# A streaming encoder layer: rounded query and expert-key products prepared ahead on GpSimd, and ScalarE in place of VectorE for the samples' outputs and probabilities

## The chip, the core and the metric
The kernel runs on one core of a Trainium2 chip. Five engines work from instruction streams of their own and wait on each other by semaphores: TensorE (PE; PEld is its weight load), VectorE (DVE), ScalarE (ACT), GpSimd (POOL) and SyncE (SP), which here issues nearly all transfers. The metric is the device time of one execution in microseconds (us), as the median of several runs.

## The reference
One layer over 512 prompt rows and 8 samples of 16 rows, in float32: an input projection, two groups of attention heads (8 FoX heads with a forget bias, 8 MLA heads from a latent), an output projection, and PEER, which for each row chooses 16 of 16,384 single-neuron experts in each of 8 heads.
```python
z = rmsnorm(x, g_mix) @ w_in                      # q | k | v | forget | q-latent | kv-latent | rope key
x = x + concat(fox_attention(z), mla_attention(z)) @ w_o
h = rmsnorm(x, g_ffn)
q = rms_scaled((h @ w_pq).reshape(T, 8, 256))     # 8 heads, two halves of 128
s1, s2 = q[..., :128] @ keys[0], q[..., 128:] @ keys[1]
v1, i1 = top_k(s1, 16);  v2, i2 = top_k(s2, 16)
sv, si = top_k(v1[..., :, None] + v2[..., None, :], 16)
e = i1[si // 16] * 128 + i2[si % 16];  g = softmax(sv)
a = einsum('tkd,td->tk', peer_u[e], h)
x = x + einsum('tk,tkd->td', gelu(a) * g, peer_v[e])
y = rmsnorm(x, g_final)
```
The outputs are y and the new keys, values, forget values and latents.

## The kernel before
The 640 rows are five tiles of 128: group X is tiles 0 to 2 of the prompt (384 rows), group Y is the prompt's last tile and the samples. Everything is written out by hand: each engine has a block (`@block.sync`, `gpsimd`, `scalar`, `tensor`, `vector`), whose instructions run in the order of the code, and every wait is a `wait_ge` on a semaphore. The stages:

- **Start and projections.** x comes in transposed (`hT`), in two halves, and is split into a rounded part `h_hi` (ScalarE, L805) and the rest `h_lo` (VectorE, L1486), as are the weights (`wr_hi` L809, `wr_lo` L1477). float32 products are made of three products of rounded parts (type fp32r): hi x hi, hi x lo, lo x hi (L1100 to L1102).
- **Prompt attention**, 32 steps (`PLAN`). A step is scores on PE, row maxima (L1591) on VectorE, exponentials on ScalarE, inverse and scaling of two probability tiles on VectorE (`normalise`, L1597 and L1600), transposes and products with the values on PE.
- **Output products** (`project_out`, L1269) of tiles 0 to 2, which begin when all four quarters of the output weights (`w_oX`, `wo_loaded`) are in and all eight head pairs are copied (`o_copied`); after each tile the norm on VectorE, and transposes into `h2TX`.
- **Choices of group X with the samples between them**, head by head: query products (L1300, in plain float32), one sample's scores, key scores (L1315), one sample's transposes and values on PE; the sixteen best by MAX8, FIND_INDEX8 and MATCH_REPLACE8 on VectorE (`half_choices`, `pair_choices`), which also scales the sample's probabilities (L1600) and copies its outputs (`copy_out`, L1616 and L1618).
- **Choices of group Y** (`later()`, one list of stages that all engines walk): gate matrices of group X (PE L1347, VectorE L1751 and L1755, ScalarE L960, GpSimd L738), queries and choices of Y, and "ahead" products (L1404, plain float32): group X times the first key block of each of the 16 turns of the loop, twelve among the gates and four after them.
- **The loop** over 128 blocks of 128 experts: dense products for group X in three rounded products each (`hh`, `hl` and `uh`, `ul`; L1451, L1452, L1455, L1433), gathered rows for group Y (GpSimd L707, VectorE L1865, L1886, L1890). It runs from about 794 us to the end.

SyncE's order in the attention is: states out, forget values in (L476, L479), then a wait for the first scores (L514), all four quarters of the output weights (L511), the rows of x for group X (L483), then a wait for the last attention output (L521).

Of the kernel before, what the change touches and what calls it, by code (L numbers as in the profile page):

```python
# [51 lines left out]
TURNS = NTD // PART  # L52
LAST_ORDER = [*range(TD, T), *range(TD)]
AHEAD = TG * GI
BEHIND = 4
IN_LOOP = STEPS - 1

# [44 lines left out]
def peer_step_kernel(nc, t_in, t_out):  # L102
# [4 lines left out]
    with ExitStack() as ctx:  # L107
# [89 lines left out]
        def group(g):  # L197
# [3 lines left out]
            def run(block, skip=0):  # L201
# [13 lines left out]
                tile("x2" + tag, [P, n, D]), tile("h2T" + tag, [P, KD, n * P], at="h2TY" if g else "hl"),  # L215
                [tile(f"wpq{tag}{k}", [P, KD, 2 * P]) for k in range(2)],
# [19 lines left out]
        eidx = tile("eidx", [P, TG * SEL], U32)  # L236

# [21 lines left out]
        ua = [tile(f"ua{k}", [P, KD, P], at=("ub0", "uh0")[k]) for k in range(2)]  # L259
# [5 lines left out]
        ahead = nc.dram_tensor("first_products", [AHEAD, P, NTD], F32, kind="Internal").ap()  # L265
        ps = ctx.enter_context(nc.psum_tensor("ps", [P, 8, 512], F32))
# [5 lines left out]
        xs_loaded, rms_ready, rstd_ready, rdiag_ready, rstd_spread = (  # L272
            sem(n) for n in ("xs_loaded", "rms_ready", "rstd_ready", "rdiag_ready", "rstd_spread"))
# [29 lines left out]
        roots_ready = sem("roots_ready")  # L303
        hh_ready, hl_ready = sem("hh_ready"), sem("hl_ready")
# [21 lines left out]
        ss3_ready, rt4_ready, y_ready, y_stored = (  # L326
            sem(n) for n in ("ss3_ready", "rt4_ready", "y_ready", "y_stored"))
# [23 lines left out]
        def probabilities(n, x):  # L351
            return prob[:, (2 * n + x) % 6] if n < FIRST else probS[:, x]

# [35 lines left out]
        def later():  # L389
# [14 lines left out]
            yield "start", 0  # L404
            yield from gates(2)
# [35 lines left out]
        def _(sp):  # L441
            ld = sp.dma_start
            ld(gm[:], t_in["gm"]).then_inc(first_loaded, 16)
            for n in range(2):
                k = slice(n * KD // 2, (n + 1) * KD // 2)
                ld(hT[:, k], t_in["xT"][:, k]).then_inc(x_loaded[n], 16)
            for n, loaded in enumerate((wr_first, wr_loaded)):
                k = slice(n * KD // 2, (n + 1) * KD // 2)
                ld(wr[:, k], t_in["wr"][:, k]).then_inc(loaded, 16)
# [37 lines left out]


# [25 lines left out]
            sp.wait_ge(s_done, 1)  # L514
            sp.wait_ge(qs_ready, 3)
            sp.wait_ge(ncs_ready, 1)
            load_out_weights(0, range(4))
            load_rows(0)
            ld(gffn[:], t_in["gffn"]).then_inc(gffn_loaded, 16)
# [3 lines left out]
            for h in range(2):  # L523
                load_query_weights(0, h)
# [5 lines left out]
            load_out_weights(1, range(2))  # L530
            for h in range(2, PH):
                sp.wait_ge(pq_done, h - 1)
                load_query_weights(0, h)
                load_keys(h)
                if h > 2:
                    load_values(h - 1)
            sp.wait_ge(pq_done, PH)
# [3 lines left out]

            sp.wait_ge(pv_done, ALL)
            load_rows(1)
            load_query_weights(1, 0)
# [28 lines left out]
            def load_ahead(a):  # L573
                ld(ua[a % 2][:].rearrange("p k e -> p (k e)"), t_in["peer_uT"][STEPS * a]).then_inc(ua_loaded[a % 2], 16)

            load_ahead(0)
            for stage_, x in later():
                if stage_ == "scores" and x + 2 < PH:
                    sp.wait_ge(pq_done, PH + x + 1)
                    load_query_weights(1, x + 2)  # L580
                elif stage_ == "ahead":
                    if x + 1 < AHEAD:
                        if x >= 1:
                            sp.wait_ge(ahead_done, x)
                        load_ahead(x + 1)
                    sp.wait_ge(ahead_copied, x + 1)
                    ld(ahead[x], aout[:]).then_inc(ahead_stored, 16)
                    if x == AHEAD - BEHIND + 1:
# [38 lines left out]
        def _(pool):  # L627
# [88 lines left out]

            pool.wait_ge(o_copied, PAIRS)
# [73 lines left out]
        def _(act):  # L791
# [8 lines left out]

            act.wait_ge(first_loaded, 16)
            for k in range(KD):
                if k % (KD // 2) == 0:
# [1199 lines left out]
```

## Time and profile before
| | us |
|---|---|
| median of 3 runs (1808.37 to 1809.66) | 1809.56 |
| the profiled execution, its own time | 1804.53 |
| its span, first to last instruction | 1802.7 |
| PE busy (95%) | 1714.2 |
| VectorE busy (86%) | 1549.6 |
| GpSimd busy (59%) | 1071.4 |
| ScalarE busy (40%) | 714.6 |

The profile is one execution. Busy times overlap, and PE counts as busy while matmuls are in its pipeline. The span moves 526 MB, 410 GB/s in the loop and far less ahead of it. Shares over the whole span hide that the stages have different limits, so rows of single stages are read below.

### The profile page before, as it was taken

The numbers are of one execution on the slowest core, as the hardware profiler recorded it, in microseconds if no ns is written. First come the engines' busy times: TensorE is split into PE (matmuls) and PEld (weight loads), VectorE is DVE, ScalarE is ACT, GpSimd is POOL, SyncE is SP. The second block draws the span as 40 slices with busy tenths as digits, with TensorE's granted clock in tenths as the row PEclk, the third lists the DMA queues.
The fourth block names the chain that finished last, engine by engine and source line by source line (L and its number), as shares of the span: only waits on it lengthen the run. The fifth ranks groups of instructions, "written<-read, shape, count | busy, mean of one in ns | idle before, by whom it ended". The sixth has DMA issues, their size and how long they took to land.

```text
span 1802.7 us, 27572 instructions
## 1 busy us (share of the span) xinstructions
PE 1714.2 (95%) x8865; PEld 1411.8 (78%) x8865; DVE 1549.6 (86%) x3230; ACT 714.6 (40%) x1189; POOL 1071.4 (59%) x776
## 2 busy tenths in 40 slices
PE   5998989999889999989999999999999999999997
PEld 5884654666477877668988898898889889888986
DVE  3318642499987988979999999999999999999999
ACT  5315640223144434334344334434443433444443
POOL 0004000035464764668887888888888888888883
PEclk9999999999889999999999999999999999999999
DMA  8122112433144546499999999999999999999997
GB/s 326 47 68 98 45 74 103 132 126 112 54 161 150 207 160 209 140 407 413 418 416 418 418 416 418 417 418 417 418 417 416 418 417 418 417 418 418 416 418 300
DMA packets 174412, 526.45 MB, mean 292 GB/s; under 512 B 18672, under 2 KB 56624, under 8 KB 170384
## 3 DMA queue, kind: packets, MB, share of 16 engines
q0 software_dynamic: 73728, 268.47, 36.7%
q1 hardware_dynamic: 75856, 232.05, 33.3%
q10 hardware_dynamic: 24768, 25.17, 4.0%
q8 instruction: 33, 0.54, 0.1%
q14 instruction: 27, 0.22, 0.0%
HBM read 491.63 MB, written 33.98 MB: 292 GB/s over the span
## 4 chain that ended last, share of the span: by engine, by line
DVE 33%; PE 25%; issue 16%; POOL 13%; DMA 6%; ACT 5%; POOLq 1%; DVEq 0%; ACTq 0%; SPq 0%
DVE ubuf L1865 8%; POOL ubuf L707 7%; POOL vbuf L707 6%; DMA ubuf<-in_peer_u,ix 5%; PE ps L1300 4%; DVE x2Y L1886 4%; PE ps L1404 4%; PE ps L1347 3%; DVE ul L1477 3%; DVE x2Y L1890 3%; PE ps L1269 2%; PE ps L1100 2%; PE ps L1102 2%; PE ps L1101 2%; ACT ga L1047 1%
## 5 line engine op out<-in xcount | busy, mean ns | idle before, releaser
L707 POOL DMA_INDIRECT ubuf<-in_peer_u,ix x256 | 430.9, 1683 | 111.1 <-issue 100.3
L707 POOL DMA_INDIRECT vbuf<-in_peer_v,ix x256 | 370.0, 1445 | 78.1 <-issue 78.1
L1865 DVE SCALAR_TENSOR_TENSOR ubuf<-ubuf,h2Y 128x1024 f32<-128x1024 f32 x256 | 303.4, 1223 | 3.4 <-DMA ubuf<-in_peer_u,ix 3.4
L1451 PE MATMUL ps<-hh,uh 128*128 128x384 f32 x896 | 301.1, 336 | 4.3 <-DVE hl L1477 4.3
L1452 PE MATMUL ps<-hl,uh 128*128 128x384 f32 x896 | 301.9, 337 | 0.0
L1433 PE MATMUL ps<-vh,acth 128*128 128x512 f32 x768 | 243.2, 397 | 7.5 <-DVE actl L1477 7.3
L1433 PE MATMUL ps<-vl,acth 128*128 128x512 f32 x768 | 241.0, 395 | 0.0
L1433 PE MATMUL ps<-vh,actl 128*128 128x512 f32 x768 | 240.8, 394 | 0.0
L1451 PEld LDWEIGHTS ps<-hh,uh 128*128 128x128 f32 x896 | 169.0, 189 | 9.8 <-issue 4.9
L1455 PE MATMUL ps<-hh,ul 128*128 128x384 f32 x896 | 175.1, 337 | 0.0
L1452 PEld LDWEIGHTS ps<-hl,uh 128*128 128x128 f32 x896 | 168.9, 188 | 4.8
L1433 PEld LDWEIGHTS ps<-vl,acth 128*128 128x128 f32 x768 | 144.6, 188 | 34.4
L1433 PEld LDWEIGHTS ps<-vh,actl 128*128 128x128 f32 x768 | 144.5, 188 | 34.2
L1433 PEld LDWEIGHTS ps<-vh,acth 128*128 128x128 f32 x768 | 142.1, 189 | 36.6 <-DVE actl L1477 13.5
L1049 ACT ACTIVATE acth<-actv 128x384 fp32r<-128x384 f32 x128 | 67.4, 526 | 251.2 <-DVE actv L1879 251.2
L1890 DVE SCALAR_TENSOR_TENSOR x2Y<-vbuf,wts,x2Y 128x1024 f32 x128 | 164.0, 1281 | 0.0
L1886 DVE SCALAR_TENSOR_TENSOR x2Y<-vbuf,wts,x2Y 128x1024 f32 x128 | 163.8, 1280 | 0.0
L1041 ACT ACTIVATE gelu<-dots 128x2 f32<-128x2 f32 x128 | 26.1, 204 | 343.0 <-DVE ubuf L1865 343.0
L1455 PEld LDWEIGHTS ps<-hh,ul 128*128 128x128 f32 x896 | 158.3, 188 | 0.0
L1477 DVE TENSOR_TENSOR vl<-vb,vh 128x1024 fp32r<-128x1024 f32 x128 | 157.1, 1227 | 0.7 <-ACT vh L1025 0.7
L738 POOL TENSOR_SCALAR asel<-iota,i1T,gT 128x128 f32<-128x128 f32 x96 | 111.3, 1168 | 74.3 <-PE ps L1347 63.9
L1477 DVE TENSOR_TENSOR ul<-ub,uh 128x1024 fp32r<-128x1024 f32 x112 | 137.2, 1225 | 2.4 <-ACT uh L1033 0.6
(364 smaller groups left out, 2992.5 us busy)
## 6 DMA issues: line engine op xcount, KB each, us to landing
vb<-in_peer_v SPq DMA_DIRECT2D x129, 512.0 KB, 6.6
ub<-in_peer_uT SPq DMA_DIRECT2D x113, 512.0 KB, 7.0
gbuf<-gate_matrix SPq DMA_DIRECT2D x68, 384.0 KB
gate_matrix<-stage ACTq DMA_DIRECT2D x12, 2048.0 KB, 8.6
wpqX<-in_wpq SPq DMA_DIRECT2D x8, 1024.0 KB, 5.2
wpqY<-in_wpq SPq DMA_DIRECT2D x8, 1024.0 KB, 5.5
ua<-in_peer_uT SPq DMA_DIRECT2D x16, 512.0 KB, 4.4
w_oX<-in_w_o SPq DMA_DIRECT2D x4, 1024.0 KB, 7.8
```

The source lines that it names most:

```text
L707: nc.gpsimd.indirect_dma_start(out=dst[slot][:, e, :], out_offset=None, in_=t_in[table], in_offset=bass.IndirectOffsetOnAxis(ix[:, group, ...
L738: ins = nc.gpsimd.tensor_scalar(asel[:, k % RING, j], iota[:], i1T[:, tok:tok + 1], gT[:, tok:tok + 1], ALU.is_equal, ALU.mult)
L1300: last = mm(out[:, c], x.wpq[h % 2][:, k, c * P:(c + 1) * P], x.h2T[:, k, :], start=(k == 0), stop=(k == KD - 1))
L1404: last = mm(ahead_bank(a), ua[a % 2][:, k], GR[0].h2T[:, k], start=(k == 0), stop=(k == KD - 1))
L1433: ins = mm(ps[:, 2 * d + half], a[:, d * P:(d + 1) * P], v[:, half * 512:(half + 1) * 512], start=False, stop=ends_turn and n == 2, skip_g ...
L1451: mm(ps[:, 6 + slot, 0:NTD], uh[slot][:, k], hh[:, k], start=(k == 0), stop=False)
L1452: mm(ps[:, 6 + slot, 0:NTD], uh[slot][:, k], hl[:, k], start=False, stop=False)
L1455: last = mm(ps[:, 6 + slot, 0:NTD], ul[s][:, k], hh[:, k], start=False, stop=(k == KD - 1))
L1477: V.tensor_tensor(low, full, high.bitcast(F32), ALU.subtract).then_inc(done, 1)
L1865: ins = V.scalar_tensor_tensor(out=ubuf[s][:, e], in0=ubuf[s][:, e], scalar=1.0, in1=row(h2Y), op0=ALU.mult, op1=ALU.mult, accum_out=dots[ ...
L1886: V.scalar_tensor_tensor(out=row(x2s), in0=vbuf[s][:, 0], scalar=wts[:, s, 0:1], in1=row(x2s), op0=ALU.mult, op1=ALU.add).then_inc(half_do ...
L1890: V.scalar_tensor_tensor(out=row(x2s), in0=vbuf[s][:, 1], scalar=wts[:, s, 1:2], in1=row(x2s), op0=ALU.mult, op1=ALU.add).then_inc(acc_don ...
```

## The change
- **Start.** SyncE loads the halves of x and wr in turn; ScalarE has a dummy copy first, so that its table is loaded; PE runs the first half of the depth for four row tiles, then the second (`row_products`).
- **Pieces.** After its work for the attention's masks, GpSimd rounds and subtracts 32 pieces of 128x1024: 16 of the query weights, 16 of the first expert keys. SyncE loads each into one of three slots in the room of x2X, and stores the rounded part and the rest to `query_rounded`, `query_rests`, `keys_rounded`, `keys_rests` in HBM. The first quarter of the output weights and the rows of x follow behind the last store.
- **Group X's normed rows** are copied as `hh` straight from PSUM by ScalarE, and VectorE subtracts `hl` (`split_normed`); `h2TX` is gone, and so are the copies and subtractions ahead of the loop. Queries of group X and the ahead products are three rounded products.
- **Samples.** ScalarE scales the samples' probabilities by VectorE's inverses (`scale_sample`) and copies their outputs (`copy_sample`).
- **Order.** The first ahead product stands before the first gates, the norm of the last tile after them. The third tile of x goes out to HBM and comes back, to make room.

SyncE, from the forget values to the query weights, before:
```order
L476 DMA lfs<-in_past_logf 64x256
L479 DMA lfs<-out_logf 8x16x1 x8
L511 DMA w_oX_123<-in_w_o 128x2048
L511 DMA w_oX_124<-in_w_o 128x2048
L511 DMA w_oX_125<-in_w_o 128x2048
L511 DMA w_oX_126<-in_w_o 128x2048
L483 DMA x2X<-in_xr 128x3x1024
L519 DMA gffn<-in_gffn 128x1024
L521 DMA iota<-in_iota 128x128
L522 DMA keysT<-in_keysT 128x2048
```
The same queue now, around the fifth piece (`piece_192` to `194` are the slots, `piece_hi` and `piece_lo` the two results):
```order
L557 DMA query_rounded<-piece_hi_200 128x1024
L557 DMA query_rests<-piece_lo_197 128x1024
L559 DMA piece_193<-in_wpq 128x1024
L557 DMA query_rounded<-piece_hi_198 128x1024
L557 DMA query_rests<-piece_lo_195 128x1024
L559 DMA piece_194<-in_wpq 128x1024
L547 DMA w_oX_124<-in_w_o 128x2048
L547 DMA w_oX_125<-in_w_o 128x2048
L547 DMA w_oX_126<-in_w_o 128x2048
L565 DMA gffn<-in_gffn 128x1024
```
And behind the last piece:
```order
L557 DMA keys_rounded<-piece_hi_199 128x1024
L557 DMA keys_rests<-piece_lo_196 128x1024
L547 DMA w_oX_123<-in_w_o 128x2048
L513 DMA x2X<-in_xr 128x3x1024
L570 DMA iota<-in_iota 128x128
```
Three quarters of the output weights stand between pieces; the first quarter and x2X moved from before all of this to the end of 32 loads and 64 stores.

ScalarE, one head of group X's choices, before:
```order
L928 ACTIVATE pqX<-ps 128x768
L929 ACTIVATE pq2X<-pqX 128x768
L937 ACTIVATE rtX<-ps 128x3
L939 ACTIVATE scbX<-ps 128x512
L940 ACTIVATE scbX<-ps 128x256
L898 ACTIVATE probTS<-ps 128x2x256
L899 ACTIVATE probTS<-ps 16x2x128
L889 ACTIVATE probS,stat<-ps,stat 128x272 x2
L910 ACTIVATE rowS<-ps 128x128
```
The same head now:
```order
L1019 ACTIVATE pqX<-ps 128x768
L1020 ACTIVATE pq2X<-pqX 128x768
L998 ACTIVATE oTY<-ps 64x4x16 x2
L1000 ACTIVATE latT<-ps 128x8x16
L1028 ACTIVATE rtX<-ps 128x3
L1030 ACTIVATE scbX<-ps 128x512
L1031 ACTIVATE scbX<-ps 128x256
L979 ACTIVATE probTS<-ps 128x2x256
L980 ACTIVATE probTS<-ps 16x2x128
L962 ACTIVATE probS,stat<-ps,stat 128x272 x2
L970 ACTIVATE probS<-probS,stat 128x272 x2
L991 ACTIVATE rowS<-ps 128x128
```
The sample's output copies (L998, L1000) stand behind the query copies, and the scaling (L970) stands between the exponentials and the next row copy.

The diff, cut to its core:
```diff
 SyncE
+            for p in range(PIECES + 2):
+                if p >= 2:
+                    sp.wait_ge(piece_rest, p - 1)
+                    sp.wait_ge(piece_stored, 32 * (p - 2))
+                    for half, to in zip((piece_hi, piece_lo), piece_of(list(zip(query_parts, key_parts)), p - 2)):
+                        ld(to, half[(p - 2) % SPLIT_SLOTS][:].bitcast(F32)).then_inc(piece_stored, 16)
+                if p < PIECES:
+                    ld(piece[p % SPLIT_SLOTS][:], piece_of([(flat_queries, first_keys)], p)[0]).then_inc(piece_loaded[p % 2], 16)
+                if p == 5:
...
+            sp.wait_ge(piece_stored, 32 * PIECES)
+            load_out_weights(0, range(1))
             load_rows(0)
...
             for h in range(2, PH):
                 sp.wait_ge(pq_done, h - 1)
-                load_query_weights(0, h)
+                load_weight_rests(h - 1)
+                load_rounded_weights(h)
...
 GpSimd
+            for p in range(PIECES):
+                s = p % SPLIT_SLOTS
+                pool.wait_ge(piece_loaded[p % 2], 16 * (p // 2 + 1))
+                nc.gpsimd.tensor_copy(piece_hi[s][:], piece[s][:]).then_inc(piece_rounded, 1)
+                pool.wait_ge(piece_rounded, p + 1)
+                nc.gpsimd.tensor_tensor(piece_lo[s][:], piece[s][:], piece_hi[s][:].bitcast(F32), ALU.subtract).then_inc(piece_rest, 1)
...
 ScalarE
+            def scale_sample(b):
+                n = FIRST + b
+                act.wait_ge(shares_ready, b + 1)
+                for x in range(2):
+                    u = (2 * n + x) % 6
+                    ins = A(probS[:, x], probS[:, x], ACT.Copy, scale=stat[:, 1, u:u + 1])
+                ins.then_inc(p_ready, 1)
...
 TensorE
+            def rounded_queries(h, c, out):
+                cols = slice(c * P, (c + 1) * P)
+                w_hi, w_lo = GR[0].wpq[h % 2], wpql
+                for k in range(KD):
+                    mm(out, w_hi[:, k, cols], hh[:, k], start=(k == 0), stop=False)
+                if h > 0:
+                    for k in range(KD):
+                        mm(out, w_hi[:, k, cols], hl[:, k], start=False, stop=False)
+                if c == 0:
+                    pe.wait_ge(rests_loaded, 16 * (h + 1))
+                for k in range(KD):
+                    last = mm(out, w_lo[:, k, cols], hh[:, k], start=False, stop=(h > 0 and k == KD - 1))
...
                 for k in range(KD):
-                    last = mm(ahead_bank(a), ua[a % 2][:, k], GR[0].h2T[:, k], start=(k == 0), stop=(k == KD - 1))
+                    mm(ahead_bank(a), ua[a % 2][:, k], hh[:, k], start=(k == 0), stop=False)
+                    mm(ahead_bank(a), ua[a % 2][:, k], hl[:, k], start=False, stop=False)
+                pe.wait_ge(ual_loaded[rest_slot(a)], 16 * rest_count(a))
+                for k in range(KD):
+                    last = mm(ahead_bank(a), ual[rest_slot(a)][:, k], hh[:, k], start=False, stop=(k == KD - 1))
...
 VectorE
             def normalise(n):
                 dve.wait_ge(exp_done, 2 * n + 2)
                 x = 2 * n % 6
+                if n >= FIRST:
+                    V.reciprocal(stat[:, 1, x:x + 2], stat[:, 1, x:x + 2]).then_inc(shares_ready, 1)
+                    return
...
+            def split_normed(t):
+                for q in range(2):
+                    part = (slice(None), slice(4 * q, 4 * q + 4), slice(t * P, (t + 1) * P))
+                    dve.wait_ge(h2t_copied, 2 * t + q + 1)
+                    V.tensor_tensor(hl[part], normed_bank(t, q).rearrange("p (c k) -> p c k", c=4), hh[part].bitcast(F32),
+                                    ALU.subtract).then_inc(h2_split, 1)
```

## Rows read from the trace of the kernel before

**Rows 1.** Stretch, length, busy PE, PEld, DVE, ACT, POOL; clock, DMA share, GB/s.
```profile
168.40:260.60 92.20, 81.28 (x671) 52.94 (x669) 58.87 (x176) 57.90 (x162) 0.03 (x1) 1.00 0.17 69
...
328.10:362.40 34.30, 34.30 (x191) 22.17 (x190) 21.38 (x119) 11.06 (x28) 0.62 (x3) 1.00 0.40 129
362.40:491.90 129.50, 122.00 (x680) 73.89 (x679) 125.50 (x577) 31.74 (x72) 59.95 (x54) 0.95 0.30 101
503.30:742.00 238.70, 226.30 (x1345) 190.44 (x1345) 207.39 (x688) 115.46 (x143) 151.89 (x136) 0.98 0.51 175
```
**Rows 2.** The chain of waits at 260: start, length, engine, work.
```profile
260.59 27.70 PE ps L1269 x64
```
**Rows 3.** Timeline of SyncE's issues and of GpSimd: start, length, engine, line, operation.
```profile
168.33 1.99 SPq L511 DMA_DIRECT2D w_oX<-in_w_o  x4
...
151.50 3.24 POOL L660 COPY qbd<-fqS 64x128 f32<-64x128 f32 x8
```
**Rows 4.** Timeline of the start, ScalarE, VectorE and PE.
```profile
7.50 1.28 ACT L805 ACT_TABLE_LOAD   x1 [7.50 <-DMA hT<-in_xT]
8.79 5.86 ACT L805 ACTIVATE h_hi<-hT,gm 128x640 fp32r<-128x640 f32 x8
...
14.56 3.11 ACT L809 ACTIVATE wr_hi<-wr 128x1696 fp32r<-128x1696 f32 x2
...
16.20 3.76 DVE L1477 TENSOR_TENSOR wr_lo<-wr,wr_hi 128x1696 fp32r<-128x1696 f32 x2
...
18.27 0.69 PE L1100 MATMUL ps<-wr_hi,h_hi 128*128 128x424 f32 x1 [18.27 <-DVE wr_lo L1477]
```
**Rows 5.** GpSimd's groups by form: shapes, count, busy us, mean ns.
```profile
L640 POOL COPY kmT<-zT 32x512 f32<-32x512 f32 x8 | 6.8, 846 | 131.6 <-ACT zS L854 131.2
L649 POOL COPY qm<-ident 4x2048 f32<-4x2048 f32 x1 | 1.9, 1889 | 0.1
L679 POOL TENSOR_TENSOR onehot2X<-onehot2X 128x768 f32<-128x768 f32 x4 | 7.4, 1848 | 0.3
```
**Rows 6.** A full stretch; times to landing of two key blocks; of the output weights.
```profile
171.00:184.00 13.00, 11.66 (x78) 7.89 (x79) 8.77 (x25) 7.98 (x25) 0.00 (x0) 1.00 1.01 419
...
ua<-in_peer_uT SPq DMA_DIRECT2D x1, 512.0 KB, 6.0
...
ua<-in_peer_uT SPq DMA_DIRECT2D x1, 512.0 KB, 3.7
...
DMA to landing us min/median/max: 4.8/7.8/12.0
```
**Rows 7.** Timeline: VectorE's scalings of a pair, with and without GpSimd at work.
```profile
381.68 3.44 POOL L676 TENSOR_TENSOR onehotX<-onehotX,i16fX 128x1536 f32<-128x1536 f32 x1
...
384.24 2.92 DVE L1600 TENSOR_SCALAR probS<-probS,stat 128x272 f32<-128x272 f32 x2
397.98 0.63 DVE L1600 TENSOR_SCALAR probS<-probS,stat 128x272 f32<-128x272 f32 x2
```
**Rows 8.** Busy times (PE first, clock third from the end); the chain's query products.
```profile
310.00:312.00 2.00, 1.96 (x3) 1.18 (x4) 0.00 (x0) 0.00 (x0) 0.00 (x0) 0.50 0.82 229
1004.26:1007.04 2.78, 2.78 (x17) 2.77 (x16) 2.78 (x6) 1.84 (x3) 2.17 (x3) 1.00 1.03 410
...
310.04 12.47 PE ps L1300 x32
327.12 10.43 PE ps L1300 x32
```
**Rows 9.** VectorE's groups of 310 to 492 by form: count, busy us, mean ns.
```profile
L1600 DVE TENSOR_SCALAR probS<-probS,stat 128x272 f32<-128x272 f32 x16 | 11.7, 769 | 0.3
L1616 DVE COPY oTY<-ps 64x64 f32<-64x64 f32 x16 | 3.4, 215 | 4.8 <-PE ps L1247 4.6
L1618 DVE COPY latT<-ps 128x128 f32<-128x128 f32 x8 | 2.3, 292 | 0.1
```
**Rows 10.** The chain of waits at two of the last ahead products.
```profile
749.10 10.34 PE ps L1404 x32
```

More of the change, by code:

```diff
@@ L352, in probabilities, with piece_of, rest_slot, rest_count @@
             return prob[:, (2 * n + x) % 6] if n < FIRST else probS[:, x]
+        def piece_of(parts, p):
+            h, half = divmod(p, 2)
+            cols = slice(half * PIECE, (half + 1) * PIECE)
+            return [a[h][:, cols] if p < QUERY_PIECES else b[p - QUERY_PIECES] for a, b in parts]
+        def rest_slot(a):
+            return 0 if a < AHEAD - BEHIND else (a - AHEAD + BEHIND) % 2
+        def rest_count(a):
+            return sum(rest_slot(e) == rest_slot(a) for e in range(a + 1))
+        def normed_bank(t, q):
+            return ps[:, (4, 6, 4, 4, 4)[t] + q]
         def late_query_cols(h):
@@ L1068, in _, with row_products @@
             identb, fmask, nmask = cb[:, 0:P], cb[:, P:2 * P], cb[:, 3 * P:3 * P + DS]
-            for n in range(23):
-                if n >= 4:
-                    pe.wait_ge(proj_copied, min(n - 3, 15))
+            def row_products(n, ks):
+                rows, out = slice(n * P, (n + 1) * P), ps[:, 2 + n % 4, 0:RW]
+                for k in ks:
+                    mm(out, h_hi(k)[:, rows], wr_hi[:, k, :], start=(k == 0), stop=False)
+                    mm(out, h_hi(k)[:, rows], wr_lo[:, k, :], start=False, stop=False)
+                    last = mm(out, h_lo[:, k, rows], wr_hi[:, k, :], start=False, stop=(k == KD - 1))
+                return last
+            pe.wait_ge(wr_split_first, 1)
+            pe.wait_ge(h_split, KD // 2)
+            for n in range(4):
+                row_products(n, range(KD // 2))
+            pe.wait_ge(w_split, 1)
+            pe.wait_ge(h_split, KD)
+            for n in range(4):
+                row_products(n, range(KD // 2, KD)).then_inc(proj_done, 1)
+            for n in range(4, 23):
+                pe.wait_ge(proj_copied, min(n - 3, 15))
                 if n >= 19:
@@ L1298, in queries @@
                         between()
+                    if g == 0:
+                        last = rounded_queries(h, c, out[:, c])
+                        continue
                     for k in range(KD):
@@ L1791, in _ @@
                     normalise(FIRST + h - 1)
-                else:
-                    copy_out(FIRST + h - 2)
-                some(items, 12)
-                if not behind_pair and h >= 2:
-                    copy_out(FIRST + h - 2)
-                some(items, 4)
+                some(items, 16)
                 if h < PH:
@@ L1815, in _ @@
             norm(TD)
-            norm(TD + 1)
             y = GR[1]
```

203 lines of the change are left out of this document (123 added, 80 removed).

## The prediction
> **What bounds the kernel now.** I read the busy times stage by stage first, then the chain that ended last, then the order of time around the two hand-overs that the change moves. The loop over the 128 expert blocks (from about 794 us on) is not touched, so only what lies ahead of it can change. Four stages count there [rows 1]. In the prompts' attention (168.4 to 260.6) each step goes from engine to engine (PE 81 of 92 us, VectorE 59, ScalarE 58), GpSimd is idle and the DMA engines are busy for 17%. The choices of group X (310 to 491.9) are PE's for the first 52 us (34.3 of 34.3 up to 362.4) and VectorE's after that (125.5 of 129.5, with PE at 122). The choices of group Y (503.3 to 742) are PE's, 226 of 239, with VectorE at 207. The last four ahead products (742 to 772) are PE's and a load's. The hand-over to see is the one at 260: the first output product starts at 260.59 [rows 2], as the last attention output is copied, because its weights had been asked for at 168.33, 92 us earlier [rows 3].
>
> **The change part by part.**
>
> **1. The start.** SyncE now asks for the first halves of x and of wr together, ScalarE loads its table before data is there, and PE multiplies half the depth of four row tiles first. Before, PE starts at 18.27, when all eight slices are split [rows 4]. Now it needs four h_hi (half of 5.86), half of wr_hi (half of 3.11) and one wr_lo (half of 3.76), one after the other from the landing at 7.5: 7.5 + 2.9 + 1.6 + 1.9 = 13.9 [rows 4]. Without the 1.28 table load that is 4.3 us earlier. PE works through the projections behind it in the same order, so I take 4.3; bounds 2 (a later split holds PE) and 5.
>
> **2. The split in the attention.** GpSimd takes 32 pieces of 128x1024 (16 of query weights, 16 of first expert keys), each with a rounding copy and a subtraction; SyncE loads each piece and stores both results. This is the term that decides. The pieces lie where x2X and w_oX0 go, so the last quarter of the output weights and the rows of x are asked for only when all 64 stores have landed, and the first output product waits for that quarter. Nothing else of the attention waits for it, so all other cost of the pieces lies beside work.
>
> GpSimd's price: no row has exactly these shapes. A copy of 512 took 0.85 and one of 2048 took 1.89, on few partitions; between them 1024 is 1.2 [rows 5]. A two-input operation on 128 partitions took 1.85 for 768; by its length, 2.4 for 1024 [rows 5]. With 0.2 of semaphores, 3.8 a piece (bounds 3.0 and 5.0).
>
> SyncE's ring: in turn p it waits for the rest of piece p-2 and for the stores of piece p-3, issues two stores, then load p. So a piece goes from its load to its stores in two turns. Four issues took 1.99 [rows 3], a little under 0.5 each; half as large, I take 0.4, so the load starts 0.8 into the turn. A 512 KB load behind a transfer of 1 MB landed in 6.0; one with less ahead of it in 3.7 [rows 6]. The piece's load has 2 x 512 KB ahead of it, so I take 6.0. Two turns are then 0.8 + 6.0 + 3.8 + 0.3 (two wake-ups) = 10.9, one turn 5.45. The floors under that are lower: 1.57 MB a piece at 419 GB/s [rows 6] is 3.75, and GpSimd alone is 3.8.
>
> GpSimd is free of its earlier work at 151.50 + 3.24 = 154.7 [rows 3], or 150.4 with part 1. The first rest is ready at 154.3 and the first stores go out. 31 turns later, at 154.3 + 31 x 5.45 = 323.3, the last stores go out. The three early quarters and gffn (3.67 MB, 8.8 us at 419 GB/s) push in after piece 5; since the first turns, which wait for stores alone, run ahead of the pace, 2.5 of that stays: 325.8. Stores land 3.5 later (2.5 for 1 MB at 419 GB/s, and 1 for the way there), and the last quarter lands 4.8 after that (the quickest of the four did [rows 6]): 334. Instead of 260.6 the output products start at 334, **+73.5** with part 1 already in it. After some 70 us without work I expect PE to begin at the lower clock: behind the norms ahead of 310, which leave it little to do, the granted clock was 0.50 (1.2 GHz) from 310 to 312, and the first head's products took 12.47 instead of 10.43 [rows 8]. That is 2 more: **+75.5**. With turns of 5.0 it is 61.5, with turns of 6.2 it is 99.
>
> A rule speaks against this place. When VectorE scaled two probability tiles while GpSimd ran a two-input operation, the pair took 2.92 (from 384.24, while GpSimd was in an operation of 3.44 begun at 381.68), and 0.63 elsewhere [rows 7]: VectorE had to wait. The attention has 64 such scalings. The Trainium skill, "SBUF — State Buffer", section "Who interferes with whom", says that VectorE in a two-port mode and GpSimd exclude each other for a whole instruction; by that the 64 scalings would wait as well and hold GpSimd in turn. The row agrees with the rule. For the forecast it changes little, as the attention has 73 us in hand; its price stands below as a rival.
>
> **3. Queries of group X in three rounded products.** An exact matmul of 384 columns is two records; 16 of them took 10.43 a head at full clock [rows 8]. A rounded one goes out each 0.174: the loop starts 16 in 2.78 (the seventeenth counted there is the tail of the one before) [rows 8]. 48 of them are 8.35: 2.08 less a head. In the first 52 us, which are PE's, this counts three times: **-6**. The split of h2 goes with it: ScalarE writes the rounded part straight from PSUM in place of h2T (same copies), VectorE's six subtractions lie after the norms and beside the first products; I cost them at nothing, and at 1.5 if the last product of head 0 has to wait for them.
>
> **4. Scaling and sample copies to ScalarE.** From 362.4 VectorE is the bound. It loses the scalings of six samples (of 11.7 for eight, at the measured mean 0.769 each, 9.2) and the copies of eight (3.4 + 2.3 = 5.7) [rows 9]: 15 of its 125.5. PE comes down from 122 by five heads x 2.08 to 112, so it doesn't take over. ScalarE, at 31.7 of 129.5 [rows 1], takes on what VectorE gives up, some 15, with room to spare; it now stands still until VectorE's inverse is there, and behind it are the row copy and the query copy of the next head. The key scores that VectorE reads next stand ahead of that wait in ScalarE's order, so I take **-14**, bounds -4 and -18.
>
> **5. Later stage.** Two ahead products of 16 exact pairs each took 10.34, so 5.17 one [rows 10]; 24 rounded ones are 4.2, one less each. Twelve of them are in 503 to 742, the first now ahead of the gates, where PE waited for VectorE: -12 for the products, -4 for the filled gap, if PE stays the bound. VectorE has only 31 us in hand there and is the bound after each pair, so I take **-10** (bounds -4 and -18).
>
> **6. Last four.** Two products go together [rows 10], then a load is waited for, then one more; each is one shorter now, with the same wait: **-3**. The splits of h2 that VectorE and ScalarE did here are gone; the load of values that ends the stage hides them, so nothing.
>
> **Sum:** +75.5 - 6 - 14 - 10 - 3 = **+42.5** on the profiled execution of 1804.5 (span 1802.7). The median of the runs is 1809.6, 5 higher, so the forecast is 1852.
>
> **The rivals.**
> (a) The pieces go at the pace of the DMA engines and of GpSimd alone, 4.0 a turn: loads get past the stores in front of them. For it: a load alone lands in 3.7, and the floors are 3.75 and 3.8. Against it: each load is queued behind 1 MB by the program's own order. The last stores go out at 154.3 + 124 + 7 (now the 3.67 MB is hardly absorbed) = 285, products start at 294: +33.5 + 2 - 33 = +2.5, and with the upper bounds of parts 4 and 5 (12 more) -9.5: 1800. This is the one that ends faster; it decides from 3.9 us a turn down. The Trainium skill ("SBUF — State Buffer", summary of rules) says to reckon with about 358 GB/s from HBM; by that no turn would be under 4.4 and this rival would be gone, but the trace shows 419 GB/s, so it stays.
> (b) In between, turns of 4.5: 31 x 0.95 = 29 less, 1823.
> (c) The lock of part 2: GpSimd waits for a scaling (half of 0.63, 0.31) before almost each of its two operations and runs nearer to its upper bound, 5.0 to 5.5 a piece; turns of 6.2, 1876.
> (d) ScalarE's stop at the inverse reaches the next scores, and part 4 gives 0 to 4: 1864.
> (e) The extra work doesn't do what it says, because PE is no bound: parts 3 and 5 give nothing: 1868.
>
> **How the numbers follow.** Forecast (turns of 5.0 to 5.9, 1838 to 1864) 0.60; (a) 0.06; (b) 0.08; (c) 0.12; (d) and (e) 0.14. The predicted time is the forecast's, 1852. Leaving out (a) and the far half of (c), the range is 1822 to 1878. Two runs of this kernel can be told apart from 0.2% on (3.6 us). Faster by more than that: 0.05, from (a) with parts 4 and 5 near their upper bounds. Within it: 0.03, the rest of (a) and the lower edge of (b). Slower: 0.92.
>
> **What would show it.** The first output product should start near 334, with PE idle for some 60 us ahead of it, the last of 64 piece stores issued some 8 us earlier, and 5.4 between the loads of pieces; a start before 300 means (a). A piece's copy and subtraction should take 1.2 and 2.4. Scaled probability pairs of the attention should stretch beyond 0.63 where pieces run, without moving the start of the products. From there to the first norm of group Y it should be some 211 us instead of 231, VectorE busy almost throughout from the third head on, and to the loop some 13 less. The prediction is wrong if products start where they did, or if the stage of group X is no shorter.

## The result: 1861.24 us, slower by 2.9%

| | before | after |
|---|---|---|
| median (4 runs each on one chip) | 1808.96 | 1861.24 (1858.85 to 1863.8) |
| ratio | | 1.0291 [1.0271, 1.0312] |
| span of the profiled execution | 1802.7 | 1857.0 |
| PE starts | 18.27 | 13.53 |
| last attention output copied (start) | 259.7 | 293.8 |
| first output product | 260.6 | 328.1 |
| first query product of group X | 310.0 | 379.0 |
| one-hots of the four pairs of heads (VectorE) | 370.9, 406.5, 442.1, 478.2 | 432.8, 469.8, 507.1, 543.3 |
| gates' values (`gateX`, VectorE) | 491.4 | 556.5 |
| first row of group Y in the loop (VectorE) | 774.7 | 827.3 |

Each line of the table is the start of the same instruction in both traces, so the differences between lines say where 54.3 us of span came from: +67.5 up to the output products, +1.5 in these and the norms, -7.1 from the first query product to the first one-hots, +3.2 over the three pairs of heads that follow, nothing up to the gates, -12.5 in the stage of group Y, and +1.8 in the loop. The last is inside what the loop differs by between kernels in which it is the same (1008.8 to 1011.8 from the first to the last of these rows, in the runs below; 1009.8 and 1011.5 here). These rows also show that the loop begins at 774 before the change, earlier than the 794 given ahead.

The chain of waits after the change, at the end of the pieces (start, length, what):

```profile
306.95 2.35 POOL piece_lo L788
...
309.32 0.32 SPq L557
...
309.68 0.43 SPq L557
...
310.16 5.58 DMA piece<-in_peer_uT
...
315.80 1.05 POOL piece_hi L786
...
316.91 2.35 POOL piece_lo L788
...
319.64 3.58 DMA keys_rests<-piece_lo
...
323.24 4.80 DMA w_oX<-in_w_o
...
328.08 29.17 PE ps L1372 x64
```

This is the hand-over of [rows 2, 3], turned round: before, the weights had been there for long; now the last quarter is asked for at 323.24, behind the last store, and PE stands until it lands. The first products take 29.17 instead of 27.70 [rows 2], behind 34 us without work: the granted clock is 0.62 on the mean of the first four microseconds and 1.00 after them. In between one reads a piece's way: the load behind the two stores of its turn 5.58, GpSimd 1.05 + 2.35, then the next stores.

The attention ahead of these products has changed too. VectorE's groups by form between 155 and 300, after the change:

```profile
L1736 DVE TENSOR_SCALAR prob<-prob,stat 128x256 f32<-128x256 f32 x16 | 20.2, 1300 | 0.3
L1736 DVE TENSOR_SCALAR prob<-prob,stat 128x384 f32<-128x384 f32 x16 | 18.3, 1183 | 0.3
```

The same scalings were 350 and 418 ns each before. The attention ends 34 us later, and only because the output weights come later still does that cost nothing.

The pairs of heads, busy times from the first to the last of their one-hots (columns as in [rows 1]), before and after:

```profile
370.99:478.31 107.32, 99.82 (x599) 62.58 (x598) 103.70 (x516) 26.82 (x66) 49.69 (x48) 0.95 0.34 115
```
```profile
432.89:543.40 110.51, 95.39 (x660) 74.55 (x660) 89.83 (x485) 35.61 (x97) 49.97 (x48) 0.89 0.42 151
```

VectorE does 13.9 us less and PE 4.4 less, and the stretch is 3.2 us longer. No engine is full any more: VectorE 90 of 110.5, PE 95. What bounds it is in the chain of waits, one pair long:

```profile
451.74 0.20 POOL krTs L766
...
452.07 1.14 PE ps L1294 x8
...
455.65 2.18 PE ps L1445 x12
...
459.17 0.59 ACT scbX L1030
...
460.75 0.93 ACT probS L962 x4
...
461.77 0.15 DVE stat L1731
...
469.90 1.68 DVE onehot2X L1837
...
471.72 4.87 POOL onehot2X L742
...
480.70 3.48 POOL onehotX L742
...
488.77 0.20 POOL krTs L766
```

It goes round: GpSimd copies a sample's new keys (L766), PE multiplies that sample's scores (L1294) and behind them the key scores (L1445), ScalarE copies and exponentiates, VectorE takes the inverse and chooses, GpSimd decodes the choices (L742), and only behind that decoding stand its copies for the next sample: 37.0 us from copy to copy. The decoding alone is 17. PE waits in it and is slower for it:

```profile
452.07 1.14 PE L1294 MATMUL ps<-kTs,qbd 128*32 128x272 f32 x8 [3.79 <-POOL krTs L766]
```

One head earlier, without the wait of 3.79 us ahead of them, the same eight products took 0.67. The busy times of the four microseconds that follow show why (clock third from the end: 0.50, the lower of its two levels, 1.2 GHz):

```profile
452.00:456.00 4.00, 3.93 (x18) 2.16 (x19) 0.76 (x2) 0.00 (x0) 0.61 (x3) 0.50 0.64 268
```

From the copy to the end of the key scores and their sums it is 7.3 us here; before the change, from the copy at 389.71, it was 4.9.

### The profile page after: what moved, and what is told of

Read it like the earlier page. It is cut to its first block, busy times and chain, and to the rows that moved or that the text cites. A ratio compares the mean times of both kernels' runs of the same rounds, so it can differ in the third digit from the quotient of the medians.

```text
span 1857.0 us, 28299 instructions
## 1 busy us (share of the span) xinstructions
PE 1709.8 (92%) x9121; PEld 1465.7 (79%) x9121; DVE 1569.4 (85%) x3193; ACT 725.6 (39%) x1227; POOL 1180.4 (64%) x840
## 3 DMA queue, kind: packets, MB, share of 16 engines
q0 software_dynamic: 73728, 268.47, 35.6%
## 4 chain that ended last, share of the span: by engine, by line
POOL 23%; PE 21%; DVE 19%; issue 18%; DMA 13%; ACT 3%; SPq 2%; POOLq 1%; DVEq 0%; ACTq 0%
POOL ubuf L773 9%; POOL vbuf L773 8%; DVE ubuf L1993 5%; DMA ubuf<-in_peer_u,ix 5%; PE ps L1475 4%; PE ps L1372 3%; DVE x2Y L2014 3%; PE ps L1411 2%; DVE ul L1610 2%; DMA piece<-in_peer_uT 2%; DMA query_rests<-piece_lo 2%; DVE x2Y L2018 2%; POOL piece_lo L788 2%; PE ps L1203 2%; PE ps L1204 2%
## 5 line engine op out<-in xcount | busy, mean ns | idle before, releaser
L773 POOL DMA_INDIRECT ubuf<-in_peer_u,ix x256 | 419.9, 1640 | 108.8 <-issue 100.7
L773 POOL DMA_INDIRECT vbuf<-in_peer_v,ix x256 | 389.4, 1521 | 78.1 <-issue 77.8
```

What stands on the lines that cost most here:

```text
L773: nc.gpsimd.indirect_dma_start(out=dst[slot][:, e, :], out_offset=None, in_=t_in[table], in_offset=bass.IndirectOffsetOnAxis(ix[:, group, ...
```

## The experiments

Each line of this table is read from the run's timeline; "attention" is the start of the last copy of an attention output, "products" the first output product, "pairs" the three distances between VectorE's one-hots. Ratios are to the kernel before on the same chip. b, c, e and k leave out a part of the kernel's work, named with each: they show causes and are no candidates.

| run | time | ratio, 95% | attention | products | pairs |
|---|---|---|---|---|---|
| before | 1808.96 | | 259.7 | 260.6 | 35.6, 35.6, 36.1 |
| the change | 1861.24 | 1.0291 [1.0271, 1.0312] | 293.8 | 328.1 | 37.0, 37.3, 36.2 |
| a two-input scaling | 1863.87 | 1.0315 [1.0298, 1.0332] | 293.1 | 331.8 | 37.5, 37.5, 36.3 |
| b query pieces only | 1804.94 | 0.9986 [0.9966, 1.0007] | 276.4 | 277.3 | 37.0, 37.2, 36.2 |
| c both | 1814.31 | 1.0049 [1.0031, 1.0067] | 280.6 | 281.5 | 37.8, 37.7, 36.4 |
| d copies early | 1850.98 | 1.0245 [1.0225, 1.0266] | 290.9 | 329.8 | 30.7, 30.7, 36.3 |
| e short subtraction | 1857.19 | 1.0273 [1.0255, 1.0292] | 260.0 | 323.8 | 37.4, 37.4, 36.3 |
| f load first | 1914.54 | 1.0591 [1.0564, 1.0618] | 271.2 | 381.3 | 37.4, 37.5, 36.3 |
| g copies early, on before | 1808.04 | 1.0004 [0.9993, 1.0015] | 258.9 | 259.9 | 36.6, 36.2, 36.1 |
| h samples on ScalarE, on before | 1805.6 | 0.9991 [0.9981, 1.0001] | 258.9 | 259.8 | 34.6, 34.6, 35.7 |
| j start, samples, copies, on before | 1802.76 | 0.9972 [0.9963, 0.9981] | 258.7 | 259.6 | 34.6, 34.6, 35.7 |
| k query pieces, PSUM | 1795.3 | 0.9929 [0.9908, 0.9951] | 277.0 | 277.9 | 30.7, 30.7, 36.6 |
| l copies early, samples on VectorE | 1860.67 | 1.0297 [1.0279, 1.0314] | 290.3 | 328.8 | 36.4, 35.7, 36.1 |
| m as j, key weights early | 1801.11 | 0.9969 [0.9957, 0.9981] | 256.7 | 257.6 | 34.6, 34.6, 35.7 |

### The ring over GpSimd (d, g, l, h)

d: the copies are issued one pair earlier, ahead of the decoding.
```diff
             pool.wait_ge(out_done, TD)
             nc.gpsimd.memset(probTS[:, :, PAST:PAST + P], 0.0).then_inc(rows_cleared, 1)
+            add_new_keys(2)
+            add_new_keys(3)
             for pair in range(PH // 2):
-                for b in range(2 * pair + 2, 2 * pair + 4):
+                for b in range(2 * pair + 4, 2 * pair + 6):
                     if b < DB:
                         add_new_keys(b)
```


> The changed kernel, with GpSimd's copies of the samples' new keys issued one pair of heads earlier, ahead of the decoding they stood behind. Theory 1 (a ring: GpSimd's decoding, its copies, the sample's scores on TensorE, the exponentials on ScalarE, VectorE's choices, decoding again; 36.8 us a pair of heads, where before VectorE alone set 35.8): the pairs fall to 32 to 34, three pairs give 8 to 14, time 1847 to 1853. Theory 2 (ScalarE's stop at the inverse, or its added copies, hold VectorE): pairs stay near 37, time 1861.

1.0245 of before where the change is 1.0291, and the loop starts at 818.2 instead of 827.3: 9 us. Two pairs are at 30.7, and the last stays at 36.3, near what it is in every run. It has another bound: ahead of its one-hots VectorE waits for the last sample's outputs, and in d's chain of waits TensorE has 32 output products of group Y (L1374) between that sample's steps, from 512.07 to 530.22. Busy times over the two pairs, in d:

```profile
436.16:497.54 61.38, 61.38 (x497) 54.64 (x496) 59.67 (x326) 24.17 (x68) 33.16 (x33) 1.00 0.53 189
```

PE is full now, 61.38 of 61.38 at clock 1.00, and VectorE nearly so. The ring was the bound. g puts the same edit on the kernel before:

> The kernel before, with GpSimd's copies of the samples' new keys one pair of heads earlier, as in the run on the changed kernel that gave 10 us. Theory 1 (before, VectorE alone sets the pairs, 103.7 busy of 107.3; the ring over GpSimd became the bound only when VectorE and TensorE got shorter): no change, within 3 us of 1806. Theory 2 (the ring was there already): 5 us or more faster.

No difference: there VectorE was the bound, as [rows 1] said. h takes the headline of the change alone, on the kernel before: `scale_sample` and `copy_sample` on ScalarE, VectorE with the inverse only, all else as it was.

> The kernel before with one part of the change alone: ScalarE scales the samples' probabilities and copies their outputs. By the prediction's term for this part, 14 us faster: 1792. By the theory of the ring over GpSimd the pairs of heads cannot go below the ring, 35 us or so: 0 to 4 faster, 1802 to 1806.

0.1%, and its interval reaches 1. Two pairs in h:

```profile
369.07:438.32 69.25, 69.25 (x434) 45.38 (x433) 60.01 (x326) 24.42 (x68) 33.98 (x36) 1.00 0.34 109
```

VectorE falls to 60 of 69, and PE, with its plain float32 queries, takes over at once: 34.6 a pair instead of 35.6. The pairs stay near 35, as expected, but it is PE that stops them and not the ring. l is d with the samples' work back on VectorE:

```diff
-                if h >= 2:
-                    copy_sample(h - 2)
...
-                scale_sample(h)
...
-                if n >= FIRST:
-                    V.reciprocal(stat[:, 1, x:x + 2], stat[:, 1, x:x + 2]).then_inc(shares_ready, 1)
-                    return
                 link(V.reciprocal(stat[:, 1, x:x + 2], stat[:, 1, x:x + 2]))
```


> The changed kernel with GpSimd's copies one pair earlier, as in the run that gave 10 us, and with the samples' scaling and output copies back on VectorE. There TensorE was busy throughout a pair of heads (61.4 of 61.4 us over two) with VectorE at 59.7. If moving the samples' work to ScalarE pays once the ring is open, VectorE is the bound again at 29.8 + 4.3 = 34.1 a pair instead of 30.7: two pairs and part of the third, 8 slower than 1851, so 1859. If ScalarE's stop at the inverse costs what VectorE saves, the time stays at 1851.

1.0297 of before: the 9 us are gone, and pairs are back at 36, longer than the 34.1 expected, with VectorE busy for 70.3 of the 72.1 us of two pairs. Neither the copies alone (l) nor the samples' work alone (the change) shortens a pair; together they give 9. Three limits lay within some 2.5 us of each other, VectorE at 35.6, PE at 34.6, the ring at 37 once PE idles in it, and taking away one shows the next.

### What stretches the attention (a, c, e, b, k)

a: the scaling as a two-input multiply, in the changed kernel. It tests the theory that only the one-input form waits.
```diff
-                    ins = V.tensor_scalar(pr, pr, stat[:, 1, x:x + 1], None, ALU.mult)
+                    ins = V.tensor_tensor(pr, pr, stat[:, 1, x:x + 1].broadcast_to([P, keys_of(n)]), ALU.mult)
```


> The changed kernel, with VectorE's scaling of the prompts' probabilities written as a two-input multiply (by the inverse, broadcast) in place of a one-input multiply by a scalar. Theory 1 (the attention was stretched because VectorE's one-input scalings wait for GpSimd's two-input subtractions): 128x384 goes from 1.20 back to about 0.6 us, the last attention output is copied near 256 to 260 instead of 294.3; the output products still wait for the pieces and start near 328, so the time stays at 1861 (3 either way). Theory 2 (transfers, or TensorE's lower clock, stretched it): the last output is still copied near 290. The time is the same by both.

The attention ends where it did, and the theory is out; a scaling of 512 columns is longer still (0.660 in the change):

```profile
L1736 DVE TENSOR_TENSOR prob<-prob,stat 128x512 f32<-128x512 f32 x16 | 16.1, 1048 | 0.3
```

Part of that is the form: in c, behind its last piece, a two-input scaling of 512 columns takes 0.688, where the one-input form takes 0.484 in the kernel before. The rest, 1.048 against 0.688, is the same stretch, so the two-input form is held as well. c, which has it on top of b, is 9 slower than b, for both reasons. What holds both is settled by e, in which GpSimd's subtraction covers 64 of 1024 columns. The rests are left out: the second store takes the rounded part again, so that as much is moved.
```diff
-                nc.gpsimd.tensor_tensor(piece_lo[s][:], piece[s][:], piece_hi[s][:].bitcast(F32), ALU.subtract)
+                nc.gpsimd.tensor_tensor(piece_lo[s][:, 0:64], piece[s][:, 0:64], piece_hi[s][:, 0:64].bitcast(F32), ALU.subtract)
```


> The changed kernel with GpSimd's subtraction cut to 64 of a piece's 1024 columns; the rests stored are a second copy of the rounded part, so the rests are left out. What sets a turn of pieces (4.9 us now): theory A, a piece's own way over two turns (0.8 of issues, 5.2 of load, 3.5 of GpSimd): without 2.2 us of GpSimd a turn is 3.8, the output products start 31 x 1.1 = 34 us earlier, near 294, time 1827. Theory B, the landing of the two stores of the turn before (4.5 behind their issue): turns stay at 4.7 to 4.9, products near 322 to 328, time 1855 to 1861. What stretched the attention: if it is the subtraction, VectorE's scalings of 128x384 go from 1.18 to 0.42 and the last output is copied near 257; if the rounding copies or the transfers do it too, it stays beyond 270.

```profile
L1736 DVE TENSOR_SCALAR prob<-prob,stat 128x384 f32<-128x384 f32 x16 | 7.0, 479 | 0.3
```

0.479 instead of 1.183, with the same transfers and the same rounding copies, and the attention ends at 260.0. The stretch was the subtraction's. b shows what it costs where pieces do not outlast the attention: 16 pieces, of the query weights. The splitting of the keys is left out, and the ahead products take parts of the query weights of the same size.
```diff
-PIECES = QUERY_PIECES + AHEAD
+PIECES = QUERY_PIECES
```


> The changed kernel with the 16 pieces of the query weights alone; the ahead products use parts of the query weights in place of the key parts that are no longer made (same sizes, other numbers), so the splitting of keys is left out. The pieces end near 240. Theory 1 (VectorE's scalings wait for GpSimd): the attention, stretched by 39 us over 140 us of pieces, is stretched by some 24 over 86 us, the last output is copied near 279 and the products start near 280: 1861 - 48 = 1813. Theory 2 (pieces cost the path only by what stands behind them in SyncE's queue): products start at 250 to 257, 1861 - 72 = 1789.

The products start at 277.3, near the first theory's 280, and the time comes to that of the kernel before, 8 below the 1813 expected: the pieces' order in SyncE's queue costs nothing any more, the stretch of 17 takes what shorter products give. c, both edits, with the keys left out as in b:

> The edits of the two runs before together: pieces of the query weights alone (key parts left out as there), and the scaling as a two-input multiply. Theory 1: products start at 256 to 259, 1861 - 70 = 1791, some 22 faster than with the pieces of the query weights alone. Theory 2: no difference between the two.

Neither theory's time came (1791, or no difference): the two-input form shortens nothing, and 1814 is 9 above b.

k leaves the prompts' exponentials in PSUM and lets VectorE scale from there, with b's pieces (and what b leaves out) and d's copies. The scores of a later step then wait for VectorE's scaling, no longer for ScalarE's exponentials, as PSUM is free only then:
```diff
-                    A(probabilities(n, x)[:, 0:nk], score_bank(n, x)[:, 0:nk], ACT.Exp, bias=stat[:, 0, u % 6:u % 6 + 1],
+                    A((score_bank if n < FIRST else probabilities)(n, x)[:, 0:nk], score_bank(n, x)[:, 0:nk], ACT.Exp, bias=stat[:, 0, u % 6:u % 6 + 1],
...
-                    ins = V.tensor_scalar(pr, pr, stat[:, 1, x:x + 1], None, ALU.mult)
+                    ins = V.tensor_scalar(pr, score_bank(n, x % 2)[:, 0:keys_of(n)], stat[:, 1, x:x + 1], None, ALU.mult)
```


> The changed kernel with the pieces of the query weights alone (key parts left out as in the run with them before, with parts of the query weights in their place), GpSimd's copies one pair earlier, and the exponentials of the prompts left in PSUM, from where VectorE scales them into SBUF. If VectorE is held only where it reads or writes both sides in SBUF beside GpSimd's subtraction (its reads of PSUM kept their length so far), the scalings take 0.3 to 0.7 and the attention ends near 260 instead of 276; with 10 from the copies, 1805 - 15 - 10 = 1780. If PSUM as a source is held too: attention to 276 or later, 1795.

The attention still ends at 277, and the time is the second theory's 1795, but not for its reason. Scalings of 512 columns while pieces run (155 to 243), and behind the last piece (244 to 277):

```profile
L1738 DVE TENSOR_SCALAR prob<-ps,stat 128x512 f32<-128x512 f32 x12 | 8.5, 746 | 0.2
```
```profile
L1738 DVE TENSOR_SCALAR prob<-ps,stat 128x512 f32<-128x512 f32 x4 | 2.8, 746 | 0.1
```

With PSUM as the source they are not held at all; the other three widths agree to the nanosecond too (613, 480, 347). But each costs 0.746 where the undisturbed scaling from SBUF costs 0.484, and the scores wait for it. So the 17 come in two parts. 10.0 are there when the first attention output is copied (197.3, before 187.3), ahead of which VectorE's other two-input products are still stretched (`qm`, 1.84 each behind 155, where the kernel before has 0.68). The other 7.3 come between the first and the last output, 79.7 instead of 72.4, in steps that are no shorter once the pieces have ended: that part is k's own price and not GpSimd's. The 10 from the copies came (0.9986 to 0.9929 of before).

### What sets a turn of pieces (e, f)

e again: with 2.2 us of GpSimd gone, the products start only 4.3 earlier. Its chain of waits at the end of the pieces:

```profile
306.04 4.30 DMA keys_rests<-piece_hi
...
310.40 0.32 SPq L557
...
310.77 3.90 DMA keys_rests<-piece_hi
...
315.10 3.57 DMA keys_rests<-piece_hi
...
318.69 5.03 DMA w_oX<-in_w_o
```

It no longer runs over GpSimd: each turn waits for the landing of the turn before's stores, 4.3 + 0.4, which is what a piece's own way was (0.8 + 5.2 + 3.5 over two turns). In the change the two lie so close that some turns end with this wait as well (the rests stored from 204.26 land 4.94 later and release the next turn). f asks for the load ahead of the stores:
```diff
                 if p < PIECES:
+                    if p >= 2:
+                        sp.wait_ge(piece_rounded, p - 1)
+                    if p >= 3:
+                        sp.wait_ge(piece_stored, 32 * (p - 2))
                     ld(piece[p % SPLIT_SLOTS][:], piece_of([(flat_queries, first_keys)], p)[0]).then_inc(piece_loaded[p % 2], 16)
                 if p >= 2:
                     sp.wait_ge(piece_rest, p - 1)
-                    sp.wait_ge(piece_stored, 32 * (p - 2))
```


> The changed kernel, with a turn's load issued ahead of its two stores instead of behind them (it still waits for the stores of the turn before). If a piece's own way over two turns sets the pace, the load no longer stands behind 1 MB of stores (5.2 to some 4 us) and a turn falls to 4.2: products start near 306, time 1839. If the landing of the stores sets it, which a load now in front of them makes no shorter: turns of 4.8 to 5.2, time 1858 to 1868.

53 slower than the change, far outside both. The median times to landing of the second stores, in the change and in f, and one such landing in f's chain of waits:

```profile
query_rests<-piece_lo SPq DMA_DIRECT2D x16, 512.0 KB, 4.5
```
```profile
query_rests<-piece_lo SPq DMA_DIRECT2D x16, 512.0 KB, 6.3
...
358.31 6.05 DMA keys_rests<-piece_lo
```

The stores now stand behind the load issued 0.4 us ahead of them and land 1.8 later, and the turn, which waits for exactly that, grows to 6.9 to 7.2. Fewer subtractions then fall into the attention, and it ends at 271.2 instead of 293.8, which agrees with e. The theory named the right wait and had its price wrong: a load put in front of a store that sets the pace is paid in every turn.

### What is left of the change that pays (j, m)

j is the kernel before with the new start, the samples on ScalarE and the early copies; queries and ahead products stay in plain float32 and no pieces are made.

> The kernel before with the new start, the samples on ScalarE, and GpSimd's copies one pair earlier; no pieces, queries and ahead products in plain float32 as before. The start gives 4.7; with the ring open the pairs fall from 35.8 to what TensorE needs, 33.3 (99.8 of 107.3 over three): 7 or 8 more. 1794, some 12 below the kernel before. If ScalarE's order holds VectorE instead, only the start's 5 remain: 1801.

0.28% faster than the kernel before (3.4 us by the medians), not 12 us. The pairs are at PE's 34.6, as in h. And the start: PE begins at 13.7, but the attention ends at 258.7, where it ends without the new start too (258.9 in h). At the loop's first row j is 0.8 ahead of h (773.1 and 773.9), less than the loop itself differs by from run to run, so that start or copies earn the 2.8 between their medians is not shown. m moves one load:
```diff
+            ld(wk[:], t_in["wk"]).then_inc(wk_loaded, 16)
             for dst, name in ((ident, "ident"), (ones, "ones"), (c_rope, "c_rope"), (c_rrow, "c_rrow"),
...
-            ld(wk[:], t_in["wk"]).then_inc(wk_loaded, 16)
             for dst, name in ((w_uq, "w_uq"), ...
```


> The kernel before with the new start, the samples on ScalarE and GpSimd's copies early (as in the run at 1802.8), and the load of the key weights, which landed at 31 and held the projections' copies, asked for ahead of ten loads of constants. If the start's 4.3 were lost to that wait alone, 1 to 3 come back: 1800. If what is gained ahead of the attention is given back where TensorE waits for VectorE and GpSimd and then runs at the lower clock (138 to 149), the attention still ends near 258.7 and the time stays at 1803.

2.0 of the start come back at the attention's end (256.7), and the time is 0.9969 of before [0.9957, 0.9981]; the interval of j (0.9972) overlaps it, so the time doesn't tell the two apart. Where the start's gain goes shows in part ahead of the attention, at four products that wait for VectorE. m, and the kernel before (timeline of PE):

```profile
143.23 3.42 PE L1157 MATMUL ps<-zT,w_uq 128*128 128x512 f32 x4 [3.54 <-DVE qmS L1610]
```
```profile
148.98 1.96 PE L1125 MATMUL ps<-zT,w_uq 128*128 128x512 f32 x4 [1.86 <-DVE qmS L1578]
```

In m they start 5.8 earlier, with the wait already over. But behind a wait of 3.54 instead of 1.86 they take 3.42 instead of 1.96 (the granted clock was 0.57 and 1.00), which leaves 4.3. At the first attention output 3.0 are left (184.3 and 187.3), and as much at the last; what took the 1.3 between was not looked into. m beats both kernels, as j does; neither has what the change was written around, the rounded products.

## The prediction, step by step

The time lies in the range, and the sign and the main term were right. Part 4 failed, in its mechanism and not only in its size. That the total is only 9 off is partly luck, as part 2 erred the other way.

**1. The start.** PE was to begin at 13.9 and began at 13.53; GpSimd was to be free at 150.4 and was at 150.3. For the pieces that was all that counted, so the sum is right here. That so little of it reaches the end of an attention without pieces (1.0 in j, 3.0 in m, against the kernel before) was not foreseen.

**2. The split.** The products start at 328.1, not 334: +67.5 for +73.5. The mechanism is the one named, and the last steps of it fit (stores landing 3.58 for 3.5, the quarter 4.80 for 4.8). Mis-sized were three terms. A load behind the stores takes 5.2, not 6.0, and GpSimd 3.46 a piece, not 3.8, so a turn is 5.0, not 5.45: the 30 undisturbed turns from 153.77 to 319.28 take 150.7. Against that the three quarters and `gffn` held one turn for 14.8, 9.8 more than the others; 2.5 had been taken. The lower clock cost 1.5 for 2. Rival (a), the pace of the DMA engines, is out: in e, GpSimd's share of it was gone and turns stayed at 4.7, because the wait for the stores of the turn before, which the prediction named and did not price, lies right under it.

**The rule against this place** was weighed, and its price looked for at GpSimd (rival (c)). GpSimd was not held in the change (2.34 to 2.40 a subtraction); VectorE was, and the attention stretched by 34. That scaled pairs would stretch without moving the start of the products was foreseen; what the stretch costs once nothing else is waited for, 17 with half the pieces (b), was not priced. The Trainium skill, "SBUF — State Buffer", section "Who interferes with whom", also says that a VectorE instruction with two inputs in SBUF contends with GpSimd's reads, and that a reduction never does. The traces agree with the first: the two-input scaling of 512 columns took 1.05 in a, and 0.688 in c where no piece ran. For the second they show less: the row maxima over 512 columns kept 0.688 in k (0.689 before), but they read PSUM.

**3. Queries.** 8.35 a head was predicted; six groups of 1.39 are 8.34. -6 was predicted for the stretch up to the first one-hots, -7.1 measured.

**4. Scaling and copies: -14 predicted, +3.2 measured.** This is the step that failed. It took VectorE's 15 us and PE's shorter queries as the only two bounds of the pairs, and asked of ScalarE's wait whether it reached the next scores. The third bound was on GpSimd, which this part does not weigh, as its 59.95 of 129.5 us in [rows 1] look like slack: what counted was not its busy time, but that its copies for the next sample stand behind 17 us of decoding (d: 9 us). And the last of the three distances is 35.7 to 36.6 in every run: with the samples' work gone VectorE waits there for PE instead (5.6 in the change). ScalarE's stop at the inverse, rival (d), gave 1864, the nearest number to the result, by luck, as l does not bear out its reason: with the ring open, moving the samples' work saves 9.

**5 and 6. Later stage.** -13 predicted, -12.5 in the profiled pair. This stage, unchanged, takes 283.3 in the profile before and 284.8 to 286.7 in g, h, j and m; as changed, it takes 270.8 to 271.7 in the change, a, d, e, f and l. So the gain is 12 to 16. What of it is the products' and what the filled gap's was not taken apart.

**The signs named.** The products were to start near 334 (328.1), the last store some 8 earlier (319.64), and the later stage to be some 13 shorter: these came. From the first products to the first norm of group Y it was to be 211 instead of 231 and is 229, VectorE was to be busy almost throughout and is for 90 of 110.5, and PE was to stand for some 60 us and stood for 34, as the attention ran on beside the pieces.

The sum was 42.5; the spans give 54.3 and the medians 52.3. Part 4 promised 17 too much; part 2 charged 6.5 too much, and part 3 promised 1 too little; the loop's 1.8 make up the rest.

## What to carry to other kernels

Before work is moved off the engine that is full, follow one whole period of the loop through every engine's queue, the idle ones too: an engine at 45% can close a ring if what the next round needs stands behind this round's work in its order. When two engines lie within 3% of each other, freeing one gives at most that; edits that each measure zero alone can give 0.5% together, as the copies and the samples' work did in the changed kernel, so try them together before dropping either. Idle time of GpSimd beside VectorE is not free room for two-input work: price it by what VectorE's SBUF operations wait for, and look at the end of that stage with the new load out of the way. And when a time comes out as a theory said (k), look whether the operation that it blames was longer beside the load than without it.

## What had not been expected of the hardware

GpSimd's rounding copies (1.04 for 128x1024) left VectorE's scalings nearly alone: 0.479 instead of 0.418 for 384 columns in e, where a subtraction of 64 columns ran as well. GpSimd's subtractions of 2.35 made them 1.18 on the mean, and 1.24 in the two-input form (a). The subtractions themselves took 2.34 to 2.40 in the change, and up to 2.88 beside the two-input form (c). Scalings that read PSUM were not lengthened at all (k), though their own price is higher. And PE pays twice for a wait: after 3.79 us without work, at a granted clock of 0.50, eight small products took 1.14 instead of 0.67, which made the ring that caused the wait longer.
